# One-row bias loads spread by a shuffle, and turns set between the layers of small expert jobs

## The chip, the cores and the metric

One core of one Trainium2 chip runs the kernel. The metric is the device time of one execution in microseconds. "The profile" is one execution recorded by the hardware profiler, with its own time. TensorE does the matmuls, VectorE and ScalarE the elementwise work, GpSimd issues the indexed DMAs, and SyncE (SP) issues the loads of weights and biases.

## The reference

One decoder layer on 1024 tokens of width 1024, in float32. A mixer (short convolution beside sliding-window attention) comes first, then a mixture of experts: each token goes to 4 of 32 experts, each expert has 1024 x 2048 and 1024 x 1024 weights and two biases.

```
def expert_block(args):
    toks, gts, e = args
    xb = h[toks]
    hid = xb @ w1[e] + b1[e]
    yb = clamped_swiglu(hid) @ w2[e] + b2[e]
    return yb * gts[:, None].astype(yb.dtype)
```

The results are added to the rows of their tokens. `b1[e]` has 2048 values, `b2[e]` has 1024.

## The kernel before, in words

The mixer and router run first. The experts then run as jobs, one for up to 256 tokens of one expert, ordered by size on the chip. There are three kinds, each in its own loop on every engine: wide jobs (over 128 tokens, 15 here), slim jobs (up to 96 tokens, 6 here) and narrow jobs (up to 128 tokens, 11 here), in this order. Slim jobs are numbered 0 to 5 in this text.

**Weights.** SP loads each expert's 12.6 MB in six loads of 2.1 MB into six slots, `w_slot`: four of w1, two of w2. A slot is filled again for job q+1 once TensorE has used it for job q (`w_used[i]`). All of SP's loads stand in one program order: a wait ahead of one holds those behind it.

**Biases.** Wide jobs take theirs from a table made at the start. Slim and narrow jobs have tokens on partitions, so every partition needs the bias along its row: SP loads it with `partition_broadcast`, one DRAM row written to many partitions. A slim job issues four loads of 32 rows of 512 values for b1 (L1328, behind the four w1 loads) and one of 96 rows of 1024 values for b2 (L1336, behind the w2 loads). A narrow job loads 128 rows of 2048 (L1347) and 128 rows of 1024 (L1350). Each waits until VectorE has read the last job's.

**A slim job on TensorE** (`slim_job`). The 96 tokens are three tiles of 32. In the first layer the four quarters of the weight columns run side by side on four 32-column groups of the array, so the result of a tile lies on all 128 partitions (L2053). The last two k steps are done tile by tile, so that tile 0 ends first. VectorE adds b1 (L1810), clips, ScalarE takes the sigmoid (L1515), VectorE multiplies (`act_rows`, L1829). TensorE then turns a tile (`slim_turn`, two transposes, L2081), ScalarE copies the turned tile to `act_T` (`slim_read_act`, L1520), and the second layer runs on it (`slim_second`, L2069): for each tile a turn and the first half of k, then the second halves of all three tiles. Each half of k uses one w2 load. ScalarE copies the results out (L1530) and multiplies b2 by the gate (L1544); VectorE joins both (L1853).

**Around it.** While a job runs, VectorE reads the next job's token list (L1732 to L1736), GpSimd gathers the next rows, and VectorE turns them into `xT` (L1287); `match_narrow` prepares the list after that. TensorE waits for `xT` at each job's start.

**A narrow job** has four chunks of 512 hidden columns: TensorE forms one (L1923), VectorE adds b1 (L1743), clips, multiplies and turns it (L1287), and the fourth is turned by TensorE (L1946); then the second layer runs (L1936).

At the start of the expert stage ScalarE copies the bias tables and, when they are turned, half of the first job's rows (L1474).

Of the kernel before, what the change touches and what calls it, by code (L numbers as in the profile page):

```python
# [23 lines left out]
P = 128  # L24
# [35 lines left out]
Q = 32  # L60
RING = 6
REL_W = 384

# [1006 lines left out]
def experts(nc, h2_rows, out_rows, w1, b1, w2, b2, cst, tri_b, ones_b, picked, gates, before, token, limits, marks):  # L1070
# [14 lines left out]
    with ExitStack() as ctx:  # L1085
# [26 lines left out]
        b1_row = sb("b1_row", [P, 2 * D])  # L1112
        b2_row = sb("b2_row", [P, D])
        hid = sb("hid", [P, 2, LW])

# [104 lines left out]
        w_used = [unit_done[2 * i + 1] for i in range(LOADS)]  # L1220
        b1_loaded = event("b1_loaded", 16)
        b2_loaded = event("b2_loaded", 16)
        hid_biased = [event(f"hid_biased{c}") for c in range(W1_LOADS)]
# [16 lines left out]
        credited_rounds = []  # L1240
        b1_spread = event("b1_spread", 64)
        b2_spread = event("b2_spread", 16)
        round_done = rounds("round_done", TILES - 1)
# [57 lines left out]
        @block.sync  # L1301
        def _(sp):
            def load_pieces(i, e):
                w, first = (w1, 2 * i * PW) if 2 * i < P1 else (w2, (2 * i - P1) * PW)
                src = w[0, e, :, first:first + 2 * PW].rearrange("o (k p) f -> p (o k) f", p=P)
                sp.dma_start(w_slot[:, i, :, :], src).then_inc(w_loaded[i].sem, 16)

            sp.wait_ge(pool_moved.sem, 32)
            sp.wait_ge(rows_moved.sem, 16)
            wide, slim_jobs, narrow_jobs, full = job_counts(sp)  # L1310
            with sp.If(wide > 0):
                with sp.Fori(0, wide) as q:
                    e = expert_of(sp, q)
                    for i in range(LOADS):
                        wait(sp, w_used[i], q - 1)
                        load_pieces(i, bass.ds(e, 1))
            with sp.If(slim_jobs > 0):
                with sp.Fori(0, slim_jobs) as s:
                    q = s + wide
                    e = expert_of(sp, q)  # L1320
                    for i in range(W1_LOADS):
                        wait(sp, w_used[i], q - 1)
                        src = w1[0, bass.ds(e, 1), 2 * i * P:2 * (i + 1) * P, :].rearrange("o (k p) f -> p (o k) f", p=P)
                        sp.dma_start(w_slot[:, i, :, :].rearrange("p (k c) f -> p k (c f)", k=2), src).then_inc(w_loaded[i].sem, 16)
                    wait(sp, hid_read[W1_LOADS - 1], s - 1)
                    for g in range(W1_LOADS):
                        src = b1[0, bass.ds(e, 1), g * LW:(g + 1) * LW].rearrange("o f -> (o f)")
                        sp.dma_start(b1_row[g * TILE:(g + 1) * TILE, 0:LW], src.partition_broadcast(TILE)).then_inc(b1_spread.sem, 16)  # L1328
                    for i in range(2):
                        wait(sp, w_used[W1_LOADS + i], q - 1)  # L1330
                        src = w2[0, bass.ds(e, 1), 4 * i * P:4 * (i + 1) * P, :].rearrange("o (k p) f -> p (o k) f", p=P)
                        sp.dma_start(w_slot[:, W1_LOADS + i, :, :].rearrange("p (k c) f -> p k (c f)", k=4),
                                     src).then_inc(w_loaded[W1_LOADS + i].sem, 16)
                    wait(sp, out_read[1], s - 1)
                    src = b2[0, bass.ds(e, 1), :].rearrange("o f -> (o f)")
                    sp.dma_start(b2_row[0:SLIM, :], src.partition_broadcast(SLIM)).then_inc(b2_spread.sem, 16)  # L1336
            with sp.If(narrow_jobs > 0):
                with sp.Fori(0, narrow_jobs) as t:
                    q = t + full
                    e = expert_of(sp, q)  # L1340
                    for i in range(LOADS):
                        wait(sp, w_used[i], q - 1)
                        load_pieces(i, bass.ds(e, 1))
                        if i == W1_LOADS - 1:
                            wait(sp, hid_read[W1_LOADS - 1], t + slim_jobs - 1)
                            src = b1[0, bass.ds(e, 1), :].rearrange("o f -> (o f)")
                            sp.dma_start(b1_row[:], src.partition_broadcast(P)).then_inc(b1_loaded.sem, 16)  # L1347
                    wait(sp, out_read[1], t + slim_jobs - 1)
                    src = b2[0, bass.ds(e, 1), :].rearrange("o f -> (o f)")
                    sp.dma_start(b2_row[:], src.partition_broadcast(P)).then_inc(b2_loaded.sem, 16)  # L1350

# [99 lines left out]
        def _(act):  # L1451
# [7 lines left out]
            for bank in ps_flat:  # L1459
# [10 lines left out]
                "p (m e) -> p m e", e=NE)).then_inc(biases_read, 1)  # L1470
            act.wait_ge(biases_read, 3)
            for i in (0, 2):
                wait(act, x_turned[i], 0)
                nc.scalar.copy(xT[:, 2 * i:2 * i + 2, :], ps_x[i][:]).then_inc(xT_read, 1)  # L1474
# [22 lines left out]
            def narrow_job(t, q):  # L1497
# [5 lines left out]
                nc.scalar.copy(act_T[:, KD - 2:KD, 0:P], ps_act[:, 0:2, :]).then_inc(actT_ready[W1_LOADS - 1].sem, 1)  # L1503
                wait(act, b2_loaded, t)
                wait(act, cur_ready, q)
# [28 lines left out]
            with act.If(slim_jobs > 0):  # L1534
                with act.Fori(0, slim_jobs) as s:
# [5 lines left out]
                    slim_read_act(s, 1)  # L1541
                    wait(act, b2_spread, s)
                    wait(act, cur_ready, q)
                    nc.scalar.activation(b2_row[0:SLIM, :], b2_row[0:SLIM, :], ACT.Copy,  # L1544
                                         scale=gate_cur[0:SLIM, 0:1]).then_inc(slim_b2.sem, 1)
                    slim_read_act(s, 2)
                    slim_read_out(s, q, 0)
# [7 lines left out]
        def _(dve):  # L1555
# [173 lines left out]
            def read_narrow_list(t):  # L1729
# [6 lines left out]
                v.tensor_reduce(gate_next[:, 0:1], list_sb[:, 0, 2:5], AX_X, ALU.add).then_inc(gate_summed.sem, 1)  # L1736

            def clip_rows(t, q, c):

                if c == 0:  # L1740
                    wait(dve, b1_loaded, t)
                wait(dve, w_used[c], q)
# [59 lines left out]
            def slim_clip_round(s, q, t):  # L1802

                if t == 0:
                    wait(dve, b1_spread, s)
                if t < TILES - 1:
# [53 lines left out]
        def _(pe):  # L1860
# [215 lines left out]
            def slim_turn(s, t):  # L2076

                wait_round(pe, slim_rows, s, t)
                for r in range(2):
                    first = t % 2 * PW + r * P  # L2080
                    last = pe.transpose(ps_act[:, r, :], act_rows[:, first:first + P], ident)  # L2081
                last.then_inc(slim_turned.sem, 1)

            def slim_job(s, q):
# [18 lines left out]
                for t in range(TILES):  # L2103
                    for k in (KD - 2, KD - 1):
                        last = slim_first(t, k)
                    last.then_inc(round_done.sem if t < TILES - 1 else w_used[W1_LOADS - 1].sem, 1)
                for t in range(TILES):
                    slim_turn(s, t)
                    slim_second(s, q, t, range(0, 4))
                for t in range(TILES):  # L2110
                    slim_second(s, q, t, range(4, KD))
# [60 lines left out]
```

## Time and profile before

| | us |
|---|---|
| median of 3 runs | 1968.42 |
| lowest and highest run | 1965.89, 1969.17 |
| profiled execution, its own time | 1970.08 |
| its span (first to last instruction) | 1968.3 |
| TensorE matmul busy | 1907.0 (97%) |
| VectorE busy | 1304.3 (66%) |
| ScalarE busy | 411.8 (21%) |

Mean granted TensorE clock: 0.990. The span holds the mixer and the routing, the wide jobs up to 1269.55 us, the slim jobs up to 1487.09 and the narrow jobs to the end. Busy shares are means over these parts. A DMA share is the time that packets took, as a share of 16 engines; packets overlap, so it can pass 1.

### The profile page before, as it was taken

Reading aid. Unit: us, or ns where it says so; the run is one execution under the profiler, and the core shown is the slowest. Engines: PE = TensorE matmul, PEld = TensorE weight load, DVE = VectorE, ACT = ScalarE, POOL = GpSimd, SP = SyncE. Lnnn points to the kernel's source line nnn. Section 1 sums busy time; section 2 is a strip of 40 time slices with the busy share of each in tenths; the row PEclk is TensorE's granted clock in tenths of the full one; section 3 lists DMA queues with packets and bytes.
Section 4 is the critical chain, followed back from the end, with each engine's and each line's share of the span. In section 5 each row is a group of like instructions: output and inputs, shape, how many; then the busy total and the mean of one; then the engine's idle time right before and its main releaser. Section 6 shows DMA issues by size and latency. Waiting matters only on the chain.

```text
span 1968.3 us, 33281 instructions
## 1 busy us (share of the span) xinstructions
PE 1907.0 (97%) x12216; PEld 1398.7 (71%) x12216; DVE 1304.3 (66%) x3757; ACT 411.8 (21%) x910; POOL 237.6 (12%) x318
## 2 busy tenths in 40 slices
PE   8999999997999999999999999999988999999996
PEld 6677777774999999999999999834334444444442
DVE  3777877764467877776666666645355767777665
ACT  2222333322011122222222222223221100001000
POOL 1222122221010011111111111110100000000000
PEclk9999999998999999999999999999999999999998
DMA  9311111005865787788888989999999999999992
GB/s 325 92 43 43 43 43 43 5 27 201 295 217 207 253 271 254 249 280 283 283 286 294 308 294 311 313 377 384 364 365 384 374 362 358 369 368 367 361 357 70
DMA packets 207582, 498.03 MB, mean 253 GB/s; under 512 B 7712, under 2 KB 14924, under 8 KB 199980
## 3 DMA queue, kind: packets, MB, share of 16 engines
q1 hardware_dynamic: 192768, 447.99, 63.4%
q0 software_dynamic: 11312, 39.85, 8.2%
q10 hardware_dynamic: 3452, 9.47, 1.2%
q8 instruction: 38, 0.62, 0.1%
q14 instruction: 12, 0.10, 0.0%
HBM read 469.88 MB, written 27.41 MB: 253 GB/s over the span
## 4 chain that ended last, share of the span: by engine, by line
PE 36%; issue 35%; DMA 3%; POOL 1%; DVE 1%; POOLq 0%; ACT 0%; DVEq 0%; ACTq 0%
PE ps_unit L1893 36%; DMA out_dram<-y_rows,idx_cur 3%; POOL x_got L1386 1%; DMA x_got<-h_rows,idx_next 0%; PE ps_list L1865 0%; POOL carrier L1382 0%; POOL out_dram L1443 0%; POOLq L1104 0%; DVE match L1570 0%; DVE reached L1618 0%; POOLq L1434 0%; POOL out_dram L1398 0%; POOLq L1273 0%; POOLq L1298 0%; DVE xT L1692 0%
## 5 line engine op out<-in xcount | busy, mean ns | idle before, releaser
L1893 PE MATMUL ps_unit<-xT,w_slot 128*128 128x136 f32 (+6 forms) x3840 | 523.1, 299 | 4.5 <-issue 3.0
L1893 PEld LDWEIGHTS ps_unit<-xT,w_slot 128*128 128x128 f32 x3840 | 518.2, 197 | 5.0 <-issue 5.0
L1923 PE MATMUL ps_unit<-w_slot,xT 128*128 128x512 f32 x704 | 306.7, 594 | 0.0
L1287 DVE STREAM_TRANSPOSE xT<-x_got 32x256 f32<-32x256 f32 x644 | 280.4, 435 | 12.3 <-DMA x_got<-h_rows,idx_next 3.8
L1893 PE MATMUL ps_unit<-act_T,w_slot 128*128 128x136 f32 (+6 forms) x1920 | 261.6, 298 | 0.1
L1893 PEld LDWEIGHTS ps_unit<-act_T,w_slot 128*128 128x128 f32 x1920 | 257.9, 190 | 2.2 <-DVE act_T L1667 1.5
L1923 PEld LDWEIGHTS ps_unit<-w_slot,xT 128*128 128x128 f32 x704 | 132.8, 190 | 163.0 <-issue 163.0
L1683 DVE STREAM_TRANSPOSE y_rows<-yT 32x256 f32<-32x256 f32 x372 | 162.1, 436 | 54.9 <-ACT yT L1489 50.0
L939 PE MATMUL ps_c<-hT,w_in_sb 128*128 128x128 f32 x1536 | 181.4, 278 | 4.2 <-DMA w_in_sb<-in_w_in_dram 4.2
L939 PEld LDWEIGHTS ps_c<-hT,w_in_sb 128*128 128x128 f32 x1536 | 176.6, 193 | 8.9 <-issue 8.6
L1382 POOL TENSOR_TENSOR carrier<-carrier 128x1 f32<-128x1 f32 x64 | 14.5, 227 | 1325.2 <-issue 614.8
L1936 PE MATMUL ps_unit<-w_slot,act_T 128*128 128x512 f32 x352 | 156.5, 597 | 3.9 <-DVE act_T L1287 3.9
L1287 DVE STREAM_TRANSPOSE act_T<-act_rows 32x64 f32<-32x64 f32 x528 | 124.6, 236 | 7.9
L2053 PE MATMUL ps_unit<-w_slot,xT 128*32 128x512 f32 x1152 | 126.1, 593 | 1.9 <-DVE xT L1287 1.9
L1936 PEld LDWEIGHTS ps_unit<-w_slot,act_T 128*128 128x128 f32 x352 | 66.4, 191 | 83.7 <-issue 78.9
L1657 DVE TENSOR_SCALAR glu<-ps_unit,b_cur 128x160 f32<-128x160 f32 (+1 forms) x120 | 50.5, 421 | 112.8 <-PE ps_unit L1893 110.5
L1482 ACT ACTIVATE sig<-glu 128x256 f32<-128x256 f32 x120 | 50.0, 417 | 245.6 <-DVE glu L1657 240.3
L2053 PEld LDWEIGHTS ps_unit<-w_slot,xT 128*32 128x32 f32 x1152 | 38.0, 110 | 80.9 <-issue 80.2
L1500 ACT ACTIVATE sig<-glu 128x256 f32<-128x256 f32 x44 | 18.3, 416 | 367.0 <-DVE glu L1747 367.0
L1665 DVE TENSOR_TENSOR sig<-sig,glu 128x160 f32<-128x160 f32 (+1 forms) x120 | 43.7, 364 | 76.8 <-ACT sig L1482 68.9
L1489 ACT ACTIVATE yT<-ps_unit,b_cur 128x256 f32<-128x256 f32 x120 | 50.3, 470 | 208.4 <-PE ps_unit L1893 208.4
L2069 PE MATMUL ps_unit<-w_slot,act_T 128*32 128x256 f32 x1152 | 67.6, 387 | 15.0 <-ACT act_T L1520 11.5
(291 smaller groups left out, 1788.8 us busy)
## 6 DMA issues: line engine op xcount, KB each, us to landing
w_slot<-in_w_dram SPq DMA_DIRECT2D x192, 2048.0 KB, 12.6
b_row<-in_b_dram SPq DMA_DIRECT2D x11, 1024.0 KB, 13.0
w_in_sb<-in_w_in_dram SPq DMA_DIRECT2D x6, 1024.0 KB, 14.6
b_row<-in_b_dram SPq DMA_DIRECT2D x11, 512.0 KB, 15.2
x_in<-in_x_dram SPq DMA_DIRECT2D x8, 512.0 KB, 3.5
x_res<-in_x_dram SPq DMA_DIRECT2D x8, 512.0 KB, 4.8
out_dram<-x ACTq DMA_DIRECT2D x8, 512.0 KB, 5.1
h_rows<-h ACTq DMA_DIRECT2D x8, 512.0 KB, 3.2
```

Of the source, the lines that this page charges most:

```text
L939: last = pe.matmul(ps_c[:, c % 2, j * P:(j + 1) * P], w_in_sb[:, k, first:first + P], hT[:, k, :], start=(k == 0), stop=(k == KD - 1))
L1287: last = nc.vector.transpose(out[c * Q:(c + 1) * Q, :, tokens], rows.rearrange("p (k c j) -> p k c j", c=P // Q, j=Q)[:, :, c, :])
L1482: nc.scalar.activation(sig[:, p % 3, :], glu[:, p % 3, :], ACT.Sigmoid, scale=ALPHA).then_inc(sig_ready[p].sem, 1)
L1489: last = nc.scalar.activation(yT[:, m, :], ps_unit[p % RING][:, u, :], ACT.Identity, bias=b2_cur[:, m:m + 1])
L1657: v.tensor_scalar(glu[:, p % 3, 0:n], ps_unit[p % RING][:, 0, 0:n], b1_cur[:, 2 * p:2 * p + 1], LIMIT, ALU.add, ALU.min).then_inc(glu_read ...
L1665: v.tensor_tensor(sig[:, p % 3, 0:n], sig[:, p % 3, 0:n], glu[:, p % 3, 0:n], ALU.mult).then_inc(scaled[p].sem, 1)
L1683: last = v.transpose(rows[:, :, c, :], yT[c * Q:(c + 1) * Q, :, a * Q:(a + 1) * Q])
L1893: last = pe.matmul(ps_unit[p % RING][:, u, 0:n], w, moving[:, k, 0:n], start=(k == 0), stop=(k == KD - 1))
L1923: last = pe.matmul(ps_hid[c], xT[:, k, 0:P], w_slot[:, c, k, :], start=(k == 0), stop=(k == KD - 1))
L1936: last = pe.matmul(ps_out[m], act_T[:, k, 0:P], w_slot[:, W1_LOADS + m, k, :], start=(k == 0), stop=(k == KD - 1))
L2053: last = pe.matmul(ps_flat[t][g * TILE:(g + 1) * TILE, :], xT[:, k, t * TILE:(t + 1) * TILE], w, start=(k == 0), stop=(k == KD - 1), tile_ ...
L2069: last = pe.matmul(ps_flat[TILES + t][g * TILE:(g + 1) * TILE, 0:PW], act_T[:, k, t * TILE:(t + 1) * TILE], w, start=(k == 0), stop=(k == ...
```

## The change

The broadcast loads of the biases go. Each slim or narrow job now loads one row per group of 32 partitions: four single rows of b1 (a quarter of b1 each in a slim job, the whole of it in a narrow one), and b2 in one load to partitions 0, 32, 64 and 96. These five loads stand ahead of the job's weight loads in SP's order, and wait until VectorE has spread the last job's. VectorE waits for them, copies one column (`bias_seen`), and spreads both by two stream shuffles, in which all 32 partitions of a group take its first one. Six ScalarE operations clear the landing buffers at the start of the stage, and SP waits for them ahead of the slim jobs.

In slim jobs the turn of tile 0 moves into the first layer, ahead of tile 2's last k step; tile 0's second layer is done in full, with the turn of tile 1 between its halves and the turn of tile 2 behind it; the first halves of tiles 1 and 2 follow, then their second halves. A turn also waits for the copy of the turn before. ScalarE copies turn 2 ahead of its multiply of b2.

```diff
+            def load_biases(j, e, first_bias, n):
+                wait(sp, bias_spread, j - 1)
+                for g in range(P // Q):
+                    sp.dma_start(b1_in[g * Q:g * Q + 1, 0:n], first_bias(g)).then_inc(bias_loaded.sem, 16)
+                src = b2[0, bass.ds(e, 1), :].rearrange("o f -> (o f)").partition_broadcast(P // Q)
+                sp.dma_start(b2_in[0:P:Q, :], src).then_inc(bias_loaded.sem, 16)
...
+            sp.wait_ge(bias_cleared, 6)
             with sp.If(slim_jobs > 0):
...
+                    load_biases(s, e, lambda g: b1[0, bass.ds(e, 1), g * LW:(g + 1) * LW], LW)
                     for i in range(W1_LOADS):
...
-                    wait(sp, hid_read[W1_LOADS - 1], s - 1)
-                    for g in range(W1_LOADS):
-                        src = b1[0, bass.ds(e, 1), g * LW:(g + 1) * LW].rearrange("o f -> (o f)")
-                        sp.dma_start(b1_row[g * TILE:(g + 1) * TILE, 0:LW], src.partition_broadcast(TILE)).then_inc(b1_spread.sem, 16)
...
-                    wait(sp, out_read[1], s - 1)
-                    src = b2[0, bass.ds(e, 1), :].rearrange("o f -> (o f)")
-                    sp.dma_start(b2_row[0:SLIM, :], src.partition_broadcast(SLIM)).then_inc(b2_spread.sem, 16)
...
+                    load_biases(t + slim_jobs, e, lambda g: b1[0, bass.ds(e, 1), :], 2 * D)
                     for i in range(LOADS):
...
+            for i in range(6):
+                cleared = b1_in[:, i * 512:(i + 1) * 512] if i < 4 else b2_in[:, (i - 4) * 512:(i - 3) * 512]
+                nc.scalar.activation(cleared, cst[:, 0:512], ACT.Copy, scale=0.0).then_inc(bias_cleared, 1)
...
+                    slim_read_act(s, 2)
+                    wait(act, bias_spread, s)
                     wait(act, cur_ready, q)
...
-                    slim_read_act(s, 2)
...
+            def spread_biases(j, n):
+                wait(dve, bias_loaded, j)
+                wait(dve, out_read[1], j - 1)
+                v.tensor_copy(bias_seen[:], b2_in[:, 0:1])
+                v.stream_shuffle(b1_row[:, 0:n], b1_in[:, 0:n], [0] * Q)
+                v.stream_shuffle(b2_row[:], b2_in[:], [0] * Q).then_inc(bias_spread.sem, 1)
+                wait(dve, bias_spread, j)
...
                 if t == 0:
-                    wait(dve, b1_spread, s)
+                    spread_biases(s, LW)
...
                 wait_round(pe, slim_rows, s, t)
+                if t > 0:
+                    wait_round(pe, slim_actT, s, t - 1)
...
                 for t in range(TILES):
-                    for k in (KD - 2, KD - 1):
-                        last = slim_first(t, k)
+                    slim_first(t, KD - 2)
+                    if t == TILES - 1:
+                        slim_turn(s, 0)
+                    last = slim_first(t, KD - 1)
                     last.then_inc(round_done.sem if t < TILES - 1 else w_used[W1_LOADS - 1].sem, 1)
-                for t in range(TILES):
-                    slim_turn(s, t)
+                slim_second(s, q, 0, range(0, 4))
+                slim_turn(s, 1)
+                slim_second(s, q, 0, range(4, KD))
+                slim_turn(s, 2)
+                for t in (1, 2):
                     slim_second(s, q, t, range(0, 4))
-                for t in range(TILES):
+                for t in (1, 2):
                     slim_second(s, q, t, range(4, KD))
```

## Rows read from the trace of the kernel before

**Rows 1.** Windows by job: stretch, length, engines' busy time, clock, DMA share, GB/s.
```profile
1306.34:1341.16 34.82, 33.11 (x398) 14.25 (x402) 17.66 (x58) 7.39 (x16) 2.87 (x4) 1.00 1.02 386
...
1410.81:1446.73 35.92, 33.11 (x402) 14.50 (x398) 16.41 (x49) 9.03 (x21) 2.85 (x4) 1.00 1.02 370
1446.73:1487.09 40.36, 34.94 (x402) 15.26 (x394) 16.39 (x49) 9.07 (x21) 2.85 (x4) 0.96 1.03 363
1487.09:1534.81 47.72, 43.77 (x110) 19.21 (x107) 28.90 (x91) 7.09 (x12) 2.85 (x4) 0.96 1.04 382
...
1576.52:1618.23 41.71, 41.71 (x107) 18.61 (x106) 30.08 (x101) 4.37 (x7) 3.02 (x4) 1.00 1.02 368
```

**Rows 2.** Timeline of TensorE in slim job 1: start, length, group, idle before.
```profile
1306.34 5.36 PE L2053 MATMUL ps_unit<-w_slot,xT 128*32 128x512 f32 x48 [1.85 <-DVE xT L1287]
...
1327.51 0.44 PE L2081 MATMUL ps_act<-cst,act_rows 128*128 128x128 f32 x2
1328.54 1.93 PE L2069 MATMUL ps_unit<-w_slot,act_T 128*32 128x256 f32 x32 [0.60 <-issue]
1330.41 0.44 PE L2081 MATMUL ps_act<-cst,act_rows 128*128 128x128 f32 x2
...
1334.26 7.11 PE L2069 MATMUL ps_unit<-w_slot,act_T 128*32 128x256 f32 x128 [0.55 <-ACT act_T L1520]
```

**Rows 3.** Timeline of SP's loads, slim jobs 0, 1 and 5.
```profile
1262.37 7.80 SPq L1332 DMA_DIRECT2D w_slot<-in_w_dram  x2
...
1275.11 16.25 SPq L1324 DMA_DIRECT2D w_slot<-in_w_dram  x4
...
1309.04 0.34 SPq L1336 DMA_DIRECT2D b_row<-in_b_dram  x1
...
1449.96 9.37 SPq L1336 DMA_DIRECT2D b_row<-in_b_dram  x1
```

**Rows 4.** Landings: last L1332 load of job 0, L1336 loads of jobs 1 and 5.
```profile
DMA to landing us min/median/max: 8.0/8.0/8.0
...
DMA to landing us min/median/max: 13.4/13.4/13.4
...
DMA to landing us min/median/max: 26.7/26.7/26.7
```

**Rows 5.** Waits around the slim jobs' end: total us, times, longest.
```profile
DVE hid L1743 <- DMA b_row<-in_b_dram: 12.4, 1, 12.4
...
ACT b_row L1544 <- DMA b_row<-in_b_dram: 7.7, 2, 5.2
```

**Rows 6.** Timeline of TensorE: second layers of slim job 5 and first narrow job.
```profile
1478.36 8.80 PE L2069 MATMUL ps_unit<-w_slot,act_T 128*32 128x256 f32 x128 [4.26 <-ACT act_T L1520]
...
1522.50 3.06 PE L1936 MATMUL ps_unit<-w_slot,act_T 128*128 128x512 f32 x4 [3.95 <-DVE act_T L1287]
```

**Rows 7.** Timeline of VectorE, slim jobs 0 and 1.
```profile
1280.07 0.15 DVE L1736 TENSOR_REDUCE gate_next<-list_sb 128x1 f32<-128x3 f32 x1
...
1307.61 1.27 DVE L1853 SCALAR_TENSOR_TENSOR y_rows<-y_rows,gate_cur,b_row 96x1024 f32<-96x1024 f32 x1
...
1324.21 0.69 DVE L1810 TENSOR_TENSOR hid<-ps_unit,b_row 128x512 f32<-128x512 f32 x1 [11.69 <-PE ps_unit L2053]
```

**Rows 8.** Timeline of ScalarE, slim job 1.
```profile
1328.07 0.37 ACT L1520 COPY act_T<-ps_act 128x256 f32<-128x256 f32 x1
```

**Rows 9.** Timeline of VectorE, a narrow job that starts at 1576.52.
```profile
1583.66 0.69 DVE L1743 TENSOR_TENSOR hid<-ps_unit,b_row 128x512 f32<-128x512 f32 x1 [4.55 <-PE ps_unit L1923]
...
1606.51 0.43 DVE L1758 SCALAR_TENSOR_TENSOR act_rows<-lin,sig 128x256 f32<-128x256 f32 x1
```

**Rows 10.** Timeline of TensorE, the same narrow job.
```profile
1609.43 0.38 PE L1946 MATMUL ps_act<-cst,act_rows 128*128 128x128 f32 x2
1609.65 8.75 PE L1936 MATMUL ps_unit<-w_slot,act_T 128*128 128x512 f32 x20
```

**Rows 11.** What ScalarE's copies at line 1474 waited for.
```profile
  PE ps_unit L1873: 13.3, 1
```

More of the change, by code:

```diff
@@ L61 @@
 RING = 6
+BIAS_LOADS = 5
 REL_W = 384
@@ L1113, in experts @@
         b2_row = sb("b2_row", [P, D])
+        b1_in = sb("b1_in", [P, 2 * D])
+        b2_in = sb("b2_in", [P, D])
+        bias_seen = sb("bias_seen", [P, 1])
         hid = sb("hid", [P, 2, LW])
@@ L1220, in experts @@
         w_used = [unit_done[2 * i + 1] for i in range(LOADS)]
-        b1_loaded = event("b1_loaded", 16)
-        b2_loaded = event("b2_loaded", 16)
+        bias_loaded = event("expert_biases_loaded", 16 * BIAS_LOADS)
+        bias_spread = event("expert_biases_spread", 1, 1)
+        bias_cleared = sem("expert_biases_cleared")
         hid_biased = [event(f"hid_biased{c}") for c in range(W1_LOADS)]
@@ L1240, in experts @@
         credited_rounds = []
-        b1_spread = event("b1_spread", 64)
-        b2_spread = event("b2_spread", 16)
         round_done = rounds("round_done", TILES - 1)
@@ L1343, in _ @@
                         load_pieces(i, bass.ds(e, 1))
[L1344 to L1350, printed above, removed]
         @block.gpsimd
@@ L1503, in narrow_job @@
                 nc.scalar.copy(act_T[:, KD - 2:KD, 0:P], ps_act[:, 0:2, :]).then_inc(actT_ready[W1_LOADS - 1].sem, 1)
-                wait(act, b2_loaded, t)
+                wait(act, bias_spread, t + slim_jobs)
                 wait(act, cur_ready, q)
@@ L1541, in _ @@
                     slim_read_act(s, 1)
-                    wait(act, b2_spread, s)
+                    slim_read_act(s, 2)
+                    wait(act, bias_spread, s)
                     wait(act, cur_ready, q)
@@ L1736, in read_narrow_list @@
                 v.tensor_reduce(gate_next[:, 0:1], list_sb[:, 0, 2:5], AX_X, ALU.add).then_inc(gate_summed.sem, 1)
+            def spread_biases(j, n):
[5 more added lines that the diff above has]
+                wait(dve, bias_spread, j)
             def clip_rows(t, q, c):
                 if c == 0:
-                    wait(dve, b1_loaded, t)
+                    spread_biases(t + slim_jobs, 2 * D)
                 wait(dve, w_used[c], q)
```

## The prediction

> **What bounds the kernel now.** I read the windows first, one for each job of the expert stage [rows 1]. A slim job in its rhythm takes 34.82 us and a narrow one 41.71; TensorE is busy for 33.1 and for all 41.71 of it, and the DMA share is 1.02 in both. The reader is to see two limits side by side, and two windows that fall out of the rhythm: the last slim job (job 5) takes 40.36 us, 5.5 more than its like, and the first narrow job 47.72 us, 6.0 more. Slim job 4, at 35.92, takes 1.1 more. Together that is 12.6 us of lateness just behind the slim stage.
>
> Why late? The waits name bias rows in both places [rows 5]: ScalarE's multiply of b2 waits for its DMA, and in the first narrow job VectorE waits 12.4 us for b1. TensorE then stands 4.26 and 3.95 us [rows 6]. But these loads aren't late by themselves. The b2 load is the last of each slim job's, so its landing dates the whole queue [rows 3, 4]: issued at 1309.04 and landed 13.4 us later in job 1 (1322.4), issued at 1449.96 and landed 26.7 later in job 5 (1476.7). Four jobs lie between: 38.6 us of transfer per slim job, against 34.82 of TensorE. The slim stage is bound by DMA; while the lag grows it is covered by the six weight slots, and from job 4 on it shows. In the narrow stage a job's transfers fit into its 41.71 us, TensorE has no gap, and nothing there can be won unless TensorE's work shrinks.
>
> **The bias loads.** Removed for each slim job: four loads of 32 rows of 2 KB and one of 96 rows of 4 KB, 0.655 MB by the code's shapes; added are 8 rows, 0.02 MB. At the 363 to 386 GB/s of the saturated windows [rows 1] that is 1.7 to 1.8 us; I take 1.75, so a slim job's transfers fall from 38.6 to 36.8 us. In a narrow job 1.57 MB goes, but TensorE sets its length, so only the first one gains: its biases now stand in the queue ahead of its weights, so the wait of 12.4 us goes, and with it all 6.0 us.
>
> **What spreads them.** VectorE gains a small copy and two shuffles per job. No shuffle is in the trace. The nearest rows are 128 partitions x 512 columns in 0.69 us and 96 x 1024 in 1.27 [rows 7]: 1.1 us per 1000 columns. Slim (512 and 1024 columns): 2.1 us with the copy. Narrow (2048 and 1024): 3.8 us. In a narrow job the spread falls into 4.55 us in which VectorE waits for the first product [rows 9]: hidden, with 0.7 to spare. If it ran longer, the last chunk has some 2.5 us more (its rows are ready at 1606.94, TensorE turns them at 1609.43 [rows 9, 10]); past about 7 us each excess microsecond would cost 11 jobs one each. From below, were the shuffle free, nothing changes. In a slim job VectorE waits over 7 us ahead of the first round, so it is hidden too.
>
> **The new wait on the load queue.** SP now holds every load of the next job until VectorE has spread this job's biases. That is behind the list read-out, so in slim job 0, where VectorE is still turning the last wide job's rows, not before 1280.07 + 0.15 + 2.1 = 1282.3 [rows 7]; then five issues of 0.34 us each [rows 3], and the first weight load starts at 1284.0 instead of 1275.11. What is in flight ahead of it lands at 1269.8 + 8.0 = 1277.8 [rows 3, 4]. So the queues run dry for 6.2 us, or 8.2 with some 2 us of start-up (8.0 us for 2.1 MB is 2.5 more than the rate asks); the wide job's scatter fills part of it. I take 6.5 lost. In later slim jobs the first weight load goes out some 10 us into the job instead of 5.5, but the loads ahead of it land 13 us and more after their issue [rows 4], so the queue doesn't run dry: nothing.
>
> The Trainium skill (*DMA: Bandwidth & Descriptors*, "How many engines") says that a load is spread over as many engines as divide its slowest dimension; a load of four rows would then sit on four of the sixteen engines, and one row on one unless software splits it. No run here shows it yet.
>
> **The turns.** In slim job 1 the first layer ends at 1327.51; the turn of tile 0 and the wait for its copy hold the second layer back to 1328.54, and between 1330.41 and 1334.26 lie two more such gaps around 1.87 us of matmuls: 3.0 us in all [rows 2]. Afterwards the transposes alone stay, 0.22 each from start to start of what follows (1609.43 to 1609.65 [rows 10]). But ScalarE copies turn 0 only behind the second sigmoid, at 1328.07 to 1328.44 [rows 8], and that chain hangs on VectorE's rounds, which don't move. So the second layer still starts at 1328.54: then 1.87 + 0.22 + 1.73 + 0.22 + 6.90 (the matmuls of [rows 2]) end at 1339.48 instead of 1341.16. TensorE's job falls by 1.7 us to 33.1. But the order has a price: tile 0's second half, and so the last weight load, is asked for at 1330.63, 24.3 us into the job; before, it was asked for behind all three first halves, at 1336.13, 29.8 in. And behind it 8.85 us of work are left rather than 5.2. ScalarE's multiply of b2 moves behind the last copy; its wait was the stall of 4.26 us, and with b2 early it costs nothing.
>
> **The other edits.** Six clears of 512 columns on ScalarE, at most 0.69 us each by [rows 7], 4.1 us, lie in 13.3 us that ScalarE waits before it copies the first rows [rows 11]; uncovered they would cost 4.1 once. SP's wait for them comes when they are long done.
>
> **The sum.** The last weight load of job 1 landed 1.05 us ahead of b2 (0.39 MB), at 1321.4; then every 38.6. Afterwards: 1321.4 + 6.5 - 1.75 = 1326.1, then every 36.8: 1363.0, 1399.8, 1436.6, 1473.3. TensorE, starting job 1 at 1306.3 as now (the gather of the next rows holds it, 1.85 us [rows 2]) and taking 33.1, asks at 1330.6, 1363.8, 1396.9, 1430.1, 1463.2. From job 3 on it waits, some 3 to 4 us per job, 10.1 in the end. Job 5 ends at 1473.3 + 8.85 = 1482.2 instead of 1487.09: 4.9 gained. Stands of 4.26 and 3.95 us were followed by half clock (1.2 of 2.4 GHz): the mean granted clock of those two windows is 0.96, and matmuls of 7.11 us took 8.80 [rows 1, 2, 6]. If that comes again in job 5 it costs 1.7: 3.2 gained. With the narrow job's 6.0 the gain is 9.2 to 10.9; I take 10. The profiled execution took 1970.08 us for a span of 1968.3 and would take 1960.1; it lies 1.7 above the median of the three runs, so 1958.4 for the median.
>
> **The rivals.**
> *The DMA isn't the limit.* If the smaller rows free more than their bytes (many short reads of one address may have held up others), so that a slim job's transfers fall under 33.1 us, then the 12.6 us go and five jobs gain 1.7: 21, giving 1947. For it: the share of 1.02 counts time of packets, not bytes. Against: 38.6 us is what the bytes make at 367 GB/s. Chance 0.10.
> *No hole in job 0.* If the scatter and early loads fill it, the 6.5 us come back and the last wait is 3.6 us: 16.5 gained, 1952. Chance 0.17.
> *Few engines carry the rows* (the rule above). Per slim job, were all eight rows on one engine, it would carry 0.024 MB where the old loads put 0.655/16 = 0.041 MB on each: 0.7 us saved instead of 1.75, 1 us back per job, over five jobs 5: gain 5, 1963. Chance 0.09.
> *Slower: the queue runs dry in every slim job.* SP's first weight load comes 4.4 us later in each job. If it were late in jobs 1 to 4 too, 17.6 us would go, and 1976 come out. It decides from 2.5 us per job on. For it: in job 0 it does happen. Against: from job 1 on 13 to 27 us of queue lie ahead. Chance 0.04. A narrow spread past 7 us (by 1 us: 11 lost, 1969) gets 0.03 for no change or worse.
> *The likeliest,* gain 7 to 14 (1954 to 1961): 0.57.
>
> **Numbers.** The three runs lie within 0.17%, so 0.2% (3.9 us) is about what can be told from no change. Faster: 0.57 + 0.10 + 0.17 and half the few-engines case with its neighbourhood, 0.88; within 0.2%: 0.07; slower: 0.05. The range reaches from the case without the hole, 1951.5, to hole at 8.2, half clock and few engines, 1963.
>
> **What would show it.** Slim jobs 1 and 2 at about 33.1 us, later ones longer, with TensorE standing ahead of the second layer's matmuls of tile 0, behind a weight load and no bias; DMA share low from 1278 to 1286; first weight load of slim job 1 near 1284; narrow jobs at 41.71, the first one too; shuffles of about 0.7, 1.2 and 2.3 us, and VectorE's wait before the first narrow product under 1 us. The prediction is wrong if slim jobs hold 33.1 to the end (DMA had room), if narrow jobs grow (the spread), or if the landings of the last weight load aren't some 37 us apart.

## The result, and the profile after

The changed kernel takes 1950.22 us (median of six runs, 1947.91 to 1959.16) against 1967.79 for the kernel before (six runs, 1964.94 to 1975.50): a ratio of 0.9917, 95% interval 0.9903 to 0.9932. The medians differ by 17.6 us; the interval of the ratio makes 13.4 to 19.1. The forecast was 1958.4, a gain of 10, in a range from 1951.5 to 1963; the time fell 1.3 us below the range.

The profiled execution took 1959.16 us, the longest of the six: the slim stage begins 6.8 us later than before (1276.38 instead of 1269.55). This isn't the change's doing: in e5, another profile of the same kernel, the stage begins at 1268.61. So only lengths of stretches are compared here. These are the windows by job for the changed kernel (columns as in [rows 1]): slim jobs 0, 1, 3, 4 and 5 and the first two narrow jobs.

```profile
1276.38:1312.54 36.16, 33.39 (x399) 12.93 (x399) 24.71 (x66) 12.81 (x25) 4.43 (x5) 1.00 0.76 270
1312.54:1347.84 35.30, 34.90 (x398) 13.47 (x402) 19.34 (x62) 6.54 (x16) 2.88 (x4) 0.95 1.02 408
...
1381.42:1414.99 33.57, 33.18 (x402) 13.02 (x398) 18.43 (x56) 8.95 (x21) 2.86 (x4) 1.00 1.02 406
1414.99:1448.57 33.58, 33.19 (x403) 13.03 (x399) 18.47 (x56) 8.96 (x21) 2.86 (x4) 1.00 1.02 407
1448.57:1482.25 33.68, 33.28 (x402) 12.89 (x394) 18.54 (x56) 8.97 (x21) 2.86 (x4) 1.00 1.04 387
1482.25:1524.07 41.82, 41.82 (x111) 18.72 (x108) 33.02 (x98) 7.10 (x12) 2.86 (x4) 1.00 0.98 354
1524.07:1565.78 41.71, 41.71 (x108) 18.61 (x107) 33.85 (x106) 4.37 (x7) 3.03 (x4) 1.00 0.93 330
```

The reader is to see that nothing falls out of the rhythm any more. The lateness of [rows 1] is gone: slim job 5 takes 33.68 us (40.36 before), the first narrow job 41.82 (47.72). The rhythm itself fell from 34.82 to 33.57. In slim jobs 1 to 4 the DMA share is still 1.02, but at 406 to 408 GB/s; before it was 363 to 386 in jobs 1 to 5. From job 0 to the first narrow job the windows add up to 247.69 us against 265.26: 17.6 less, as much as the medians differ.

The next view is the timeline of TensorE in slim job 3 of the changed kernel, the counterpart of [rows 2].

```profile
1381.42 5.33 PE L2067 MATMUL ps_unit<-w_slot,xT 128*32 128x512 f32 x48
...
1401.77 0.44 PE L2097 MATMUL ps_act<-cst,act_rows 128*128 128x128 f32 x2
1402.14 1.06 PE L2067 MATMUL ps_unit<-w_slot,xT 128*32 128x512 f32 x8
1403.60 1.93 PE L2083 MATMUL ps_unit<-w_slot,act_T 128*32 128x256 f32 x32 [0.39 <-issue]
1405.46 0.44 PE L2097 MATMUL ps_act<-cst,act_rows 128*128 128x128 f32 x2
1405.83 1.93 PE L2083 MATMUL ps_unit<-w_slot,act_T 128*32 128x256 f32 x32
...
1408.06 7.11 PE L2083 MATMUL ps_unit<-w_slot,act_T 128*32 128x256 f32 x128
```

No wait for a weight load stands ahead of 1405.83, where the prediction had TensorE wait 3 to 4 us from job 3 on. The only idle time is 0.39 us ahead of tile 0's second layer.

VectorE in the same job (the first three rows) and in the narrow job at 1524.07 (the last three): bias copy, shuffles, and the first product with its wait.

```profile
1387.52 0.15 DVE L1747 COPY bias_seen<-b_in 128x1 f32<-128x1 f32 x1
...
1387.60 0.73 DVE L1748 STREAM_SHUFFLE b_row<-b_in 128x512 f32<-128x512 f32 x1
...
1399.26 0.69 DVE L1824 TENSOR_TENSOR hid<-ps_unit,b_row 128x512 f32<-128x512 f32 x1 [9.66 <-PE ps_unit L2067]
...
1526.68 2.50 DVE L1748 STREAM_SHUFFLE b_row<-b_in 128x2048 f32<-128x2048 f32 x1
...
1529.08 1.34 DVE L1749 STREAM_SHUFFLE b_row<-b_in 128x1024 f32<-128x1024 f32 x1
...
1531.20 0.69 DVE L1757 TENSOR_TENSOR hid<-ps_unit,b_row 128x512 f32<-128x512 f32 x1 [0.78 <-PE ps_unit L1937]
```

The shuffles end well ahead of the products: VectorE still waits 9.66 us for TensorE in the slim job, and 0.78 of the 4.55 of [rows 9] are left in the narrow one.

### The profile page after: what moved, and what is told of

The parts are those of the page before. It is cut to its first block, busy times and chain, and to the rows that moved or that the text cites. A ratio compares the mean times of both kernels' runs of the same rounds, so it can differ in the third digit from the quotient of the medians.

```text
span 1957.4 us, 33478 instructions
## 1 busy us (share of the span) xinstructions
PE 1910.8 (98%) x12216; PEld 1394.1 (71%) x12216; DVE 1354.3 (69%) x3842; ACT 414.1 (21%) x916; POOL 238.4 (12%) x318
## 4 chain that ended last, share of the span: by engine, by line
issue 40%; PE 30%; DMA 4%; POOL 1%; DVE 1%; POOLq 0%; ACT 0%; DVEq 0%
PE ps_unit L1907 29%; DMA out_dram<-y_rows,idx_cur 4%; POOL x_got L1387 1%; DMA x_got<-h_rows,idx_next 1%; PE ps_list L1879 0%; POOL carrier L1383 0%; POOL out_dram L1444 0%; POOLq L1105 0%; POOLq L1301 0%; DVE match L1574 0%; DVE reached L1622 0%; POOL out_dram L1399 0%; ACT xT L1478 0%; POOLq L1435 0%; POOLq L1276 0%
## 5 line engine op out<-in xcount | busy, mean ns | idle before, releaser
L1290 DVE STREAM_TRANSPOSE xT<-x_got 32x256 f32<-32x256 f32 x644 | 280.4, 435 | 11.9 <-DMA x_got<-h_rows,idx_next 3.4
L1498 ACT ACTIVATE y_rows<-y_rows,gate_cur 128x1024 f32<-128x1024 f32 x30 | 32.8, 1142 | 167.9 <-DVE y_rows L1687 167.9
## 6 DMA issues: line engine op xcount, KB each, us to landing
w_slot<-in_w_dram SPq DMA_DIRECT2D x192, 2048.0 KB, 11.3
```

Of the source, the lines that this page charges most:

```text
L1290: last = nc.vector.transpose(out[c * Q:(c + 1) * Q, :, tokens], rows.rearrange("p (k c j) -> p k c j", c=P // Q, j=Q)[:, :, c, :])
L1498: last = nc.scalar.activation(y_rows[:, h, :], y_rows[:, h, :], ACT.Copy, scale=gate_cur[:, h:h + 1])
```

## The experiments

No run has a lower median than the change as it is, though e10 and e12, one execution each, come within 1.5 us of e5. In the table, "before" is the kernel before on the same chip (e1 to e4 ran on one, e5 to e8 on a second, e9 to e12 on a third), and "five jobs" the time from the start of slim job 1 to the start of the first narrow job in the profiled execution. "Spacing" is the mean distance between the landings of the last load of slim jobs 1 to 5, worked out as in the prediction (issue plus time to landing). Once the loads wait for free slots it follows TensorE's pace: in the profiled execution of the change that is so from job 3 on (33.6 and 33.8 to jobs 4 and 5), in e5 not yet (33.2 each time). In e3 and e6 the transfers have idle time, and it is left out. A row without a ratio has the time of one execution.

| run | median us | before | ratio (95%) | five jobs | spacing |
|---|---|---|---|---|---|
| kernel before, profile | 1970.08 | | | 180.75 | 38.56 |
| changed kernel, profile | 1959.16 | | | 169.71 * | 33.45 |
| e1 loads only | 1955.97 | 1967.27 | 0.9944 (0.9931 to 0.9958) | 174.24 | 33.26 |
| e2 turns only | 1966.63 | 1967.27 | 1.000 (0.9989 to 1.001) | 175.94 * | 38.23 |
| e3 biases behind w1 | 1954.95 | 1967.27 | 0.9939 (0.9925 to 0.9952) | 169.70 * | |
| e4 before, b2 on 128 rows | 1961.67 | 1967.27 | 0.9975 (0.9966 to 0.9985) | 175.94 * | 36.7 (jobs 2 to 5) |
| e5 the change again | 1949.52 | 1968.41 | 0.9906 (0.9891 to 0.9921) | 168.01 | 33.16 |
| e6 biases behind w1 again | 1953.77 | 1968.41 | 0.992 (0.9907 to 0.9934) | 170.54 * | |
| e7 extra, 4 x 32 rows | 1954.58 | 1968.41 | | 171.07 | 34.74 |
| e8 extra, 4 x 32 distinct rows | 1955.39 | 1968.41 | | 172.91 | 34.85 |
| e9 extra, 96 rows | 1956.00 | 1970.37 | | 174.22 | 35.17 |
| e10 extra, 128 rows | 1950.77 | 1970.37 | | 170.24 | 34.60 |
| e11 extra, 64 rows in a block | 1954.29 | 1970.37 | | 170.47 | 34.72 |
| e12 extra, every second of 128 | 1950.98 | 1970.37 | | 168.01 | 34.19 |

\* with 1.7 us (e6: 2.5) of half clock at the start of job 1, told below.

**e1 and e2: each part alone.** e1 is the change with the old order of turns, with this edit; e2 is the kernel before with the new one, the same lines the other way round. ScalarE's copy of turn 2 and a turn's wait for the copy before it go with them.

```diff
-                    slim_first(t, KD - 2)
-                    if t == TILES - 1:
-                        slim_turn(s, 0)
-                    last = slim_first(t, KD - 1)
+                    for k in (KD - 2, KD - 1):
+                        last = slim_first(t, k)
...
-                slim_second(s, q, 0, range(0, 4))
-                slim_turn(s, 1)
-                slim_second(s, q, 0, range(4, KD))
-                slim_turn(s, 2)
-                for t in (1, 2):
+                for t in range(TILES):
+                    slim_turn(s, t)
                     slim_second(s, q, t, range(0, 4))
...
```

> The bias part alone: one-row loads and shuffles, but TensorE's and ScalarE's order of turns as in the kernel before. Theory (the old loads of 32 and 96 rows slowed every transfer around them): with them gone the queue runs above 390 GB/s in the slim jobs, the last w2 load of each job lands a constant time after its issue, slim jobs 1 to 5 take 34.8 us each, the first narrow job 41.8; gain over the kernel before about 12 us, so near 1956, and 5 to 7 us slower than the whole change. Rival (the prediction's sum: only the bytes count): landings 36.8 us apart, so the latency of the w2 loads grows by 2 us per job, about 370 GB/s; the time would be near 1956 too, since the old order asks for the last load late, but the whole change would then not be faster than this one.

> The turns alone: new order on TensorE and ScalarE, bias loads as in the kernel before. Theory: transfers stay the limit at 38.6 us per slim job, so the shorter TensorE job only turns into waits for weights and b2; the first narrow job still waits for b1; no gain, 0 to 3 us. Rival (the turns' saving is real on its own): 1.2 to 1.7 us for each of six jobs, 7 to 10 us.

The loads alone gain 11.3 us, the turns alone 0.6, which is no change; both together 18.9 (e5, on another chip). In e1 the reader is to see that the transfers gain on TensorE instead of falling behind: these are the loads of L1342 (second half of w2) in slim jobs 1 and 5 of e1, each row the time from issue to landing.

```profile
DMA to landing us min/median/max: 21.8/21.8/21.8
...
DMA to landing us min/median/max: 15.3/15.3/15.3
```

Issued at 1306.42 and 1445.95, they landed at 1328.2 and 1461.3: 133.0 us for four jobs, 33.26 each. Before it was 38.56 ([rows 3, 4]). So the bias loads held the queue for 5.3 us per job; their bytes make 1.75. And at 33.3 the transfers are faster than any slim job of either kernel, so all 12.6 us of lateness went, and the turns, with no weight load to wait for, pay in full: 34.82 - 33.57 = 1.25 us in each of five jobs.

In e2 there is nothing to gain, because TensorE only comes to the same loads sooner. Its timeline in slim job 5 and in the first narrow job:

```profile
1471.83 3.44 PE L2069 MATMUL ps_unit<-w_slot,act_T 128*32 128x256 f32 x32 [4.08 <-DMA w_slot<-in_w_dram]
...
1519.28 3.68 PE L1936 MATMUL ps_unit<-w_slot,act_T 128*128 128x512 f32 x4 [5.10 <-DVE act_T L1287]
```

The wait of [rows 6] for b2 became one for w2, and the first narrow job took 48.99 us. In the profiles, each of one execution, the stretch from slim job 0 to the first narrow job takes 265.26 us before, 251.03 in e1, 262.60 in e2 and 244.82 in e5: gains of 14.2, 2.7 and 20.4. They say the same as the medians in kind, with less between the whole and the sum of its parts.

**Where the 5.3 us are.** Slices of 2 us show it without a new run. First slim job 3 of the kernel before (1375.98 to 1410.81), then the job of e1 that stands at almost the same times (1375.91 to 1410.74); the last three columns are clock, DMA share, GB/s.

```profile
1376.00:1378.00 2.00, 2.00 (x24) 0.77 (x20) 0.23 (x1) 1.71 (x6) 0.00 (x0) 1.00 1.04 363
1378.00:1380.00 2.00, 2.00 (x24) 0.78 (x20) 1.17 (x3) 1.03 (x1) 0.72 (x2) 1.00 1.03 297
1380.00:1382.00 2.00, 2.00 (x28) 0.59 (x21) 0.23 (x2) 0.00 (x0) 0.94 (x1) 1.00 1.02 307
...
1384.00:1386.00 2.00, 2.00 (x24) 0.64 (x20) 0.00 (x0) 0.00 (x0) 0.00 (x0) 1.00 1.09 311
1386.00:1388.00 2.00, 2.00 (x24) 0.53 (x18) 0.00 (x0) 0.00 (x0) 0.00 (x0) 1.00 1.00 317
...
1392.00:1394.00 2.00, 2.00 (x24) 0.54 (x19) 0.15 (x1) 0.00 (x0) 0.00 (x0) 1.00 1.08 311
1394.00:1396.00 2.00, 2.00 (x24) 0.65 (x20) 1.58 (x5) 0.42 (x1) 0.00 (x0) 1.00 1.01 317
1396.00:1398.00 2.00, 1.59 (x14) 0.33 (x6) 1.61 (x5) 0.70 (x2) 0.00 (x0) 1.00 1.06 297
1398.00:1400.00 2.00, 1.81 (x32) 1.13 (x32) 1.74 (x5) 0.45 (x2) 0.00 (x0) 1.00 0.94 348
```

```profile
1376.00:1378.00 2.00, 2.00 (x24) 0.70 (x20) 0.30 (x1) 1.77 (x5) 0.00 (x0) 1.00 0.99 414
1378.00:1380.00 2.00, 2.00 (x24) 0.79 (x20) 1.10 (x3) 0.96 (x1) 0.79 (x2) 1.00 1.00 410
1380.00:1382.00 2.00, 2.00 (x28) 0.64 (x24) 0.30 (x3) 0.00 (x0) 0.87 (x1) 1.00 1.02 410
...
1384.00:1386.00 2.00, 2.00 (x24) 0.65 (x20) 0.15 (x1) 0.00 (x0) 0.00 (x0) 1.00 1.06 283
1386.00:1388.00 2.00, 2.00 (x24) 0.56 (x20) 0.00 (x0) 0.00 (x0) 0.00 (x0) 1.00 1.02 348
...
1392.00:1394.00 2.00, 2.00 (x24) 0.56 (x20) 0.21 (x1) 0.00 (x0) 0.00 (x0) 1.00 1.03 426
1394.00:1396.00 2.00, 2.00 (x24) 0.61 (x20) 1.58 (x5) 0.42 (x1) 0.00 (x0) 1.00 1.02 426
1396.00:1398.00 2.00, 1.52 (x14) 0.33 (x6) 1.62 (x5) 0.77 (x2) 0.00 (x0) 1.00 0.98 406
1398.00:1400.00 2.00, 1.88 (x33) 1.14 (x33) 1.67 (x5) 0.44 (x2) 0.00 (x0) 1.00 1.05 438
```

In the kernel before three stretches of the job move about 300 GB/s at a DMA share of about 1, where most of the rest has 410 to 440: the engines are as busy and move less. Without the old bias loads the first and the last stretch are gone; the last ended with the landing of b2, at 1399.7. The one in the middle, from 1384 on, stays in e1: GpSimd's indexed transfers are in flight there (in e1 the scatter issued at 1379.40 and the gather issued at 1382.44, which lands 7.8 us later).

An estimate from these slices: against e1 the kernel before moves 0.53 MB less in the first stretch and 0.85 MB less in the last, 1.3 and 2.0 us at e1's 415 GB/s. With the loads' own 0.655 MB, 1.6 us at that rate, this makes 4.9 of the 5.3 us. The experiments e4 and e7 to e12 ask what about these loads is slow.

**e4: the kernel before, b2 to 128 partitions instead of 96.** More bytes, another shape.

```diff
-sp.dma_start(b2_row[0:SLIM, :], src.partition_broadcast(SLIM)).then_inc(b2_spread.sem, 16)
+sp.dma_start(b2_row[:], src.partition_broadcast(P)).then_inc(b2_spread.sem, 16)
```

> The kernel before, with b2 of a slim job loaded to 128 rows instead of 96: 0.13 MB more per slim job, nothing else. Theory (it is the shape of the load, 96 rows, and not the bytes or the broadcast, that slows the queue): the slow stretch of about 6 us per job goes, landings come 36.5 to 37.2 us apart instead of 38.6, the waits for b2 in slim jobs 4 and 5 go or shrink: 4 to 9 us faster than the kernel before. Rival (bytes count): landings 38.9 apart, 0 to 2 us slower.

One line gains 5.6 us although it adds 0.13 MB per job. The b2 landings of slim jobs 2 and 5 lie 110.0 us apart (1356.5 and 1466.5), 36.7 per job; no job waits for a bias, slim jobs 3 and 4 hold 34.82, and the first narrow job takes 41.90:

```profile
1411.43:1446.25 34.82, 33.11 (x402) 14.47 (x398) 16.41 (x49) 9.15 (x21) 2.86 (x4) 1.00 1.02 392
...
1481.21:1523.11 41.90, 41.90 (x110) 18.68 (x107) 28.91 (x91) 7.10 (x12) 2.85 (x4) 1.00 1.04 383
```

The shape of the b2 load thus cost 38.56 - 36.7 + 0.3 (the bytes added, at 400 GB/s) = 2.2 us per job; over jobs 1 to 5 the landings lie 37.1 apart, which makes 1.7. The slices gave 2.0. One more sign: before, b2 lands 1.8 to 2.0 us behind the last weight load of slim jobs 1 to 5, and here, with a third more bytes, 1.3 in four of these five (slim job 5: 1465.2 and 1466.5).

**e7 to e12: the change with one suspect put back.** Each adds, behind a slim job's w1 loads, a load into a tile `extra` that nothing reads. This is e9's:

```diff
+                    wait(sp, extra_loaded, s - 1)
+                    src = b2[0, bass.ds(e, 1), :].rearrange("o f -> (o f)")
+                    sp.dma_start(extra[0:SLIM, :], src.partition_broadcast(SLIM)).then_inc(extra_loaded.sem, 16)
```

These lines stand ahead of the w2 loads. In the last one e10 has `extra[:]` and `P` rows, e11 `extra[0:P // 2, :]` and `P // 2`, e12 `extra[0:P:2, :]` and `P // 2`. e7 and e8 put 32 rows of 512 values into each quarter of the tile instead:

```diff
+                    for g in range(W1_LOADS):
+                        src = b1[0, bass.ds(e, 1), g * LW:(g + 1) * LW].rearrange("o f -> (o f)")
+                        sp.dma_start(extra[g * TILE:(g + 1) * TILE, 0:LW], src.partition_broadcast(TILE)).then_inc(extra_loaded.sem, 16)
```

In e7 a quarter takes one repeated row of b1, in e8 32 different rows of w1.

> The change, plus per slim job the four old loads of b1 (one DRAM row to 32 partitions each, 0.26 MB in all) into a tile that nobody reads, behind the w1 loads. Bytes alone: 0.65 us of transfer per job. Theory (loads to 32 rows slow the queue): a stretch of some 4 to 5 us at 300 GB/s comes back in each slim job, transfers take 35 to 36 us per job, the landings of the last w2 load grow by 1.5 to 2.5 us per job, and slim jobs 4 or 5 begin to wait for weights.

> As the run with four extra loads to 32 partitions, but each reads 32 different DRAM rows of 2 KB instead of one row 32 times. If the shape on the SBUF side (32 rows over sixteen engines) slows the queue, the slow stretch is the same as with the broadcast, 300 GB/s for 4 to 5 us. If reading one address many times does, there is no slow stretch, and landings grow by no more than 0.7 us per job.

0.26 MB brings TensorE back to waiting for w2 (0.78 to 1.19 us in slim jobs 3 to 5 of e7) and raises the spacing from 33.16 to 34.74, 1.6 us where the bytes make 0.65. With 32 different rows it is no better (34.85, and TensorE waits in four jobs). So the reads of one address, which the prediction named as a rival's reason, aren't the cause of these loads' price.

> The change with one more load in each slim job, behind the job's w1 loads: the second layer's bias spread by the transfer over 96 partitions as before, 0.39 MB, into a tile that nobody reads. By bytes alone (406 GB/s) it costs 0.97 us: the transfers of a slim job go from 33.2 to 34.2 us, and slim jobs 3 to 5 from 33.57 to at most 34.2. The row theory (a load to 96 partitions holds the transfers near 300 to 350 GB/s for some microseconds) wants about 4 us: transfers of about 37 us, waits for w_slot in TensorE, slim jobs of 36 us and more once the lead is used up, and a stretch below 350 GB/s in each job.

> The same with 128 partitions, 0.52 MB. By bytes alone 1.3 us: transfers of 34.5 us, slim jobs of at most 34.5. The row theory expects just that, and so a faster kernel than with 96 rows although a third more is moved; a theory by which every spread load is dear (many reads of one row of DRAM) expects it slower than 96 rows, with transfers of 38 us.

The direction of the row theory held, its size did not: 96 rows gave a spacing of 35.17, not 37, and slim jobs 2 to 5 of 34.9 to 35.7, not 36. Still, the load to 96 partitions costs the five jobs 6.2 us (174.22 against e5's 168.01), and the one to 128, with a third more bytes read from one address, only 2.2. Why the same 96 rows cost about 2 us beyond their bytes per job behind w2 in the kernel before, and some 1.0 (35.17 - 33.16 - 0.97) behind w1 here, stays open. Here the load runs beside the indexed transfers (379, 272, 334 and 324 GB/s in the slices from 1380 to 1388), which are slow without it; whether that hides part of its price, no run tells.

> The same with 64 partitions in one block, 0 to 63, 0.26 MB. By bytes alone 0.65 us: transfers of 33.85 us. If which partitions are written decides (those of one half of the tile share few ways into it), this one is slow, with transfers of 34.5 us or more, slim jobs above 34.4 and waits for w_slot near 1 us, and e12 is not. If the number of rows decides, both are alike.

> The same 64 rows and 0.26 MB, on every second partition of all 128. If which partitions are written decides: transfers of 33.9 us, slim jobs of 33.6 to 33.9, no stretch below 350 GB/s behind the extra load. If the number of rows decides: as e11, 34.5 us or more.

The last two move the same bytes from the same row into the same number of partitions. One window each, slim job 4 of e11 and then of e12:

```profile
1407.91:1442.40 34.49, 33.24 (x402) 13.02 (x398) 18.58 (x55) 8.95 (x21) 2.86 (x4) 1.00 1.02 398
```

```profile
1406.64:1440.22 33.58, 33.18 (x402) 13.03 (x398) 18.45 (x56) 8.95 (x21) 2.86 (x4) 1.00 1.02 406
```

On every second partition of the whole tile the load costs nothing that TensorE sees (168.01 us for five jobs, as without it); in a block on partitions 0 to 63 it costs 2.5, the job moves 398 instead of 406 GB/s, and TensorE waits up to 1.20 us for w2. The spacing is 34.19 and 34.72; bytes alone make 33.8, so about 0.4 us of e12's price isn't explained by either theory. The stretch of 354 and 272 GB/s from 1380 to 1384 in e12, where less than 350 was not expected, lies beside the indexed transfers as in e1.

The Trainium skill (*SBUF — State Buffer*, "Door 1: The DMA port swizzle") says that bits of the partition's number decide which of 16 ports a transfer writes through, and that partitions 0 to 63 reach the same 8 ports as 0 to 31. e7, e11 and e12 agree with it. It doesn't settle the 96 rows: by its table 96 rows put no more rows on any port than 128 do, and yet they cost 0.6 us more per job here (35.17 against 34.60).

**e3 and e6: no hole in slim job 0.** The bias loads stand behind w1 instead of ahead, so w1 doesn't wait for the spread. e6 repeats e3 beside the change on one chip.

```diff
-                    load_biases(s, e, lambda g: b1[0, bass.ds(e, 1), g * LW:(g + 1) * LW], LW)
                     for i in range(W1_LOADS):
...
+                    load_biases(s, e, lambda g: b1[0, bass.ds(e, 1), g * LW:(g + 1) * LW], LW)
```

> The whole change, but in slim jobs the five bias loads (and SP's wait for the last spread) stand behind the four w1 loads instead of ahead of them. Theory: the hole in the transfers of slim job 0 (6 us with almost no traffic) closes, the latency of later loads falls by about 6 us, and the time does not move, since the queue has room in every slim job: within 2 us of the whole change. Rival (the prediction's term: the hole is worth 6.5 us, as transfers limit the slim jobs): 5 us or more faster than the whole change.

> The change as it is, on the same chip as the runs beside it. Theory: ratio 0.992 to the kernel before again, slim jobs 2 to 5 at 33.6 us, traffic at 406 GB/s in them. Any other ratio (0.994, that of the run with the loads behind w1) would say that the two versions do not differ.

> The version with the bias loads behind the w1 loads of a slim job, on the same chip as the change itself. In the profiles the slim stage and the first narrow job took 249.2 us with it and 247.7 with the change, 1.5 apart; all else before and after is the same. Theory: 0 to 3 us slower than the change (in job 0 the gather of the next rows lands later when weight loads run beside it). Rival (the hole costs): 2 us or more faster.

Filling the hole makes the kernel 4.3 us slower (1953.77 against 1949.52), where the prediction had it 6.5 us faster. Slim jobs 0 and 1 of e5 and then of e6:

```profile
1268.61:1303.61 35.00, 33.39 (x400) 12.93 (x399) 24.70 (x66) 11.66 (x24) 4.42 (x5) 1.00 0.74 263
1303.61:1337.21 33.60, 33.20 (x399) 13.10 (x403) 19.34 (x62) 7.67 (x17) 2.87 (x4) 1.00 1.02 406
```

```profile
1269.48:1306.95 37.47, 33.39 (x400) 12.93 (x399) 24.81 (x66) 13.13 (x25) 4.42 (x5) 0.98 0.97 357
1306.95:1343.08 36.13, 35.74 (x398) 13.42 (x402) 19.34 (x62) 6.19 (x15) 2.87 (x4) 0.93 0.91 342
```

The gather of job 1's rows lands 10.7 us after its issue in e5 and 13.2 in e6, where weights are in flight beside it all along. TensorE stands for it: 3.82 us instead of 1.35, which makes job 0 2.5 longer. The other profiles agree: in slim job 0 the gather takes 10.3 to 11.9 us in every run with the hole, and 12.5 to 13.9 in the five without it (the kernel before, e2, e3, e4, e6). Then the granted clock falls to 1.2 GHz for a moment (0.93 in the window) and job 1 takes another 2.5.

## Why the prediction was wrong

**What bounds the kernel: right.** The slim stage was bound by its transfers, at 38.56 us per job. With them at 33.2 slim jobs 2 to 5 hold TensorE's pace (job 1 but for the half clock below), and the whole gain lies between 1276.38 and 1524.07.

**The bias loads: the step that failed.** "At the 363 to 386 GB/s of the saturated windows that is 1.7 to 1.8 us; I take 1.75, so a slim job's transfers fall from 38.6 to 36.8 us." The loads were priced by their bytes at the rate of a mean over the job. They were in part what made that rate low: 5.3 us went (38.56 to 33.26 in e1), some 2 of it the shape of b2 (e4, the slices), 1.75 the bytes, and the remaining 1.5 or so the b1 loads by subtraction (1.3 by the slices; e7 shows 0.9 beyond the bytes, with the loads beside the indexed transfers). So two signs that the prediction named against itself came: the slim jobs hold one length to the end, and the landings lie 33 us apart, not 37.

The trace of the kernel before already held a hint. The sum sets the last weight load of job 1 1.05 us ahead of b2 by b2's bytes, at 1321.4. It was issued at 1304.67 and landed at 1320.4, 2.0 us ahead; this is its time from issue to landing (L1332):

```profile
DMA to landing us min/median/max: 15.7/15.7/15.7
```

The rival "The DMA isn't the limit" (0.10, 1947) is what happened; its reason, many reads of one address, fell with e8 and e10. Its sum was 12.6 + 5 x 1.7 = 21; measured is 12.6 + 5 x 1.25 = 18.9, to which job 0 adds up to 1.8 (35.00 in e5 against 36.79) and from which half clock takes 1.7 in the profiled execution of the change. The medians say 17.6 and, on e5's chip, 18.9.

**The hole: its place right, its price wrong in sign.** Stretches of 3 us in slim job 0 of the changed kernel show it, and SP's loads after it:

```profile
1282.00:1285.00 3.00, 3.00 (x33) 0.91 (x34) 2.91 (x8) 0.00 (x0) 0.00 (x0) 1.00 0.50 206
1285.00:1288.00 3.00, 3.00 (x34) 0.91 (x30) 2.87 (x13) 1.64 (x2) 0.00 (x0) 1.00 0.02 5
1288.00:1291.00 3.00, 3.00 (x33) 0.91 (x29) 1.08 (x1) 1.83 (x2) 1.78 (x2) 1.00 0.00 1
```

```profile
1289.25 1.76 SPq L1316 DMA_DIRECT2D b_in<-in_b_dram  x4
...
1292.82 5.94 SPq L1338 DMA_DIRECT2D w_slot<-in_w_dram  x4
```

The first bias load goes out 12.9 us into the stage (predicted 12.75), the first weight load 16.4 (predicted 14.45), and nothing moves for some 7 us. Job 1's last weight load lands 57.3 us into the stage in e5 (predicted 56.6; so near partly by luck, as the start of that sum was 1.0 us late). But with 33.2 us per job that lateness doesn't grow: in e5 TensorE asks for it (24.4 us into job 1, at 1328.0) 2 us after it has landed. What the working left out is the gather behind the hole, which is issued while few weights are in flight (1285.33 in e5, 0.3 us behind the first weight load) and lands sooner: the hole gains 4.3 us (e6), some of it half clock.

**The turns: right in kind, a quarter too much.** The second layer begins 22.18 us into the job (predicted 22.20). But a turn between two products costs 0.37 from start to start (1405.46 to 1405.83), not the 0.22 of a narrow job's [rows 10], and tile 0's second half 1.86 instead of 1.73: the job takes 33.57, not 33.1. That the turns alone are worth nothing is e2; that most of their gain would go into waits for weights followed from 36.8 us and fell with it.

**The first narrow job: right in size.** 47.72 to 41.82 by the profile, 5.9 of the 6.0 predicted. The reason given, biases ahead of the weights in the queue, isn't needed for it: in e4 the narrow job's biases stand where they stood, and with less lag behind the slim stage it takes 41.90.

**The spread: right.** 0.74, 1.36 and 2.49 us for 512, 1024 and 2048 columns (predicted 0.7, 1.2, 2.3); 0.78 us left in the narrow job (0.7), whose length stays 41.71.

**The clears: hidden as predicted.** They run from 470.6 us on, six of 0.61 us; SP's first load behind its wait for them goes out at 1232.4.

**Few engines, or a queue run dry in every job: no.** Either would show as a longer spacing or slim jobs; they are 33.16 and 33.57. In a slim job of e1 the trace has four packets of 2 KB, one for each row of b1, so these rows weren't split; which engines carried them it doesn't show.

**Half clock.** In the profiled execution job 1 begins with TensorE 2.51 us idle and the same 48 matmuls take 7.05 instead of 5.36; after 1.35 (e5) and 1.85 us ([rows 2]) they take 5.36. That is the 1.7 us by which its five jobs exceed e5's. But they also take 5.36 in e11, after 2.50 us idle: the length of the stand alone doesn't decide it here, and what does stays open.

## What to carry to other kernels

Price a transfer that is removed by the stretch in which it runs, not by its bytes at the mean rate: cut a job into slices of 2 us, look at what is in flight where the DMA share is 1 and the GB/s are few, and take that load out to see whether the slice recovers. Ask which partitions a load writes; here one row for each group of 32 and a spread on an idle engine beat a broadcast to 32 or 96 partitions, and even a broadcast to all 128 beat one to 96. Where two resources run level, two edits can be worth more together (18.9 us) than the sum of each alone (11.3 + 0.6 by medians, on another chip; 20.4 against 14.2 + 2.7 in the profiles).

## What the runs showed of the hardware that I had not expected

A load to part of the partitions slows what is in flight beside it: about 300 GB/s instead of 410 to 430 at the same DMA share, in two stretches of 4 to 8 us in a slim job of the kernel before. GpSimd's indexed transfers do it too (283 and 348 GB/s in e1). Which partitions counts: 64 rows in a block cost five jobs 2.5 us, on every second partition none; by which mechanism isn't shown. In slim job 0 an indexed gather lands 10.7 us after its issue behind a hole in the loads (e5), and 13.2 without one (e6).
